# Expert blocks of 160 tokens instead of 128, with the weights held in TensorE for gate and up

## The chip, the cores and the metric

The kernel runs on one core of a Trainium2 chip. The metric is the time of one execution on the device, in microseconds; lower is better. Three timed runs of the kernel before took 2639.56 to 2641.23 us, with a median of 2639.73 us.

## What is computed

One decoder layer over 2048 tokens of 1024 numbers in float32: normalisation, one projection, a short convolution beside a causal stick-breaking attention of 8 heads, a mix and a second normalisation, and then a mixture of experts, which the change is about:

```
eidx, w = route(h, router_w, router_b)       # each token chooses 2 of 32 experts
...
    a = jnp.matmul(xblk, w_gate[e])          # tokens x 1024 by 1024 x 512
    u = jnp.matmul(xblk, w_up[e])            # tokens x 1024 by 1024 x 512
    return jnp.matmul(jax.nn.silu(a) * u, w_down[e])   # tokens x 512 by 512 x 1024
```

The 4096 choices (2048 tokens, 2 each) are spread over the experts by the data. Evaluating the reference on its inputs gives between 99 and 183 tokens for an expert. Sixteen experts have more than 128 tokens, and none has more than 183; one alone (expert 30, with 183) has more than 160. In blocks of 128 that makes 32 + 16 = 48 blocks, in blocks of 160 it makes 32 + 1 = 33.

## The kernel before

The stages follow each other with a barrier between them: `norm_input`, `project`, `attend`, `mix`, `route`, `experts`, `combine`. Each engine runs its own hand-written list of instructions, and semaphores order the engines. Nothing else schedules: an instruction that waits holds everything behind it on its engine.

`route` ranks the tokens of each expert and gives each choice a slot; slots are grouped in blocks, and each expert has at least one block. `experts` walks over the blocks in a loop over experts (`in_order`): all but the last block of an expert run the body `slot` with `following = None`, and the last one runs it with `following` set to the next expert, whose weights are then prepared beside the block's own work.

Float32 products are made from two parts each: `hi`, rounded to the format fp32r, and `lo`, the rest. A product is three matmuls: hi by hi, hi by lo, lo by hi. ScalarE makes `hi` of the weights (`high`, L1372), VectorE makes `lo` of gate and up (`low`, L1411), and GpSimd makes `lo` of down (L1346). SyncE loads the next expert's raw weights (2 MB for each of the three, L1323) as soon as the `lo` part of the current one is made.

In a block TensorE does this, in order: gate (24 matmuls, tokens stationary, 512 weight columns moving, into `gate_ps`), up in two halves (48 matmuls of 256 moving columns, into `half_ps`), turning the product back so that it has the hidden index on the partitions (4 transposes, L1482), turning the next block's tokens (8 transposes, L1454), and down (24 matmuls, turned product stationary, 512 weight columns moving, into `out_ps`). ScalarE applies the silu (L1385), VectorE multiplies gate and up (L1433), and both split the turned product (L1390, L1437).

Of the kernel before, what the change touches and what calls it, by code (L numbers as in the profile page):

```python
# [22 lines left out]
F32 = mybir.dt.float32  # L23
# [21 lines left out]
SLOT_BLOCKS = (SEQ * TOP_K + EXPERTS * P) // P  # L45
SLOTS = SLOT_BLOCKS * P
# [462 lines left out]
def attend(nc, const, w_raw, w_landed, w_out, qk_dram, v_dram, mixed_dram):  # L509
# [32 lines left out]
    with ExitStack() as ctx:  # L542
# [14 lines left out]
        head_out = [m_.sb(f"a_head_out{i}", [HEAD_DIM, BANK]) for i in range(2)]  # L557
        z_ps = [m_.ps(f"a_z_ps{i}", [P, 2, BANK]) for i in range(Z)]
# [16 lines left out]
        out_sent = [m_.sem(f"a_out_sent{i}") for i in range(2)]  # L575

        with nc.Block() as block:

            @block.sync
            def _(sp):  # L580
# [14 lines left out]
                for head in range(HEADS):  # L595
                    for group in range(TG):
                        g = TG * head + group
                        row = D_CONV + head * HEAD_DIM
                        sp.wait_ge(out_ready, g + 1)
                        sp.dma_start(mixed_dram[row:row + HEAD_DIM, group * BANK:(group + 1) * BANK],  # L600
                                     head_out[g % 2][:]).then_inc(out_sent[g % 2], 16)
                    if head + 2 < HEADS:
                        stage_in(head + 2)
                for b in range(2):
                    sp.wait_ge(out_sent[b], 16 * (TG * HEADS // 2))

            @block.gpsimd
# [435 lines left out]
def route(nc, logits, weight, position_id, first_block, more_blocks, idle_blocks, slots, raw, raw_landed, router_b,  # L1043
# [7 lines left out]
    with ExitStack() as ctx:  # L1051
# [28 lines left out]
        row_of, block_of = m.sb("r_row_of", [P, TILES]), m.sb("r_block_of", [P, TILES])  # L1080
        token = m.sb("r_token", [P, TILES])
        count_i, count = m.sb("r_count_i", [P, P], I32), m.sb("r_count", [P, P])
        row_hot = [m.sb(f"r_row_hot{k}", [P, TILES, P]) for k in range(TOP_K)]
        block_hot = [m.sb(f"r_block_hot{k}", [P, TILES, SLOT_BLOCKS]) for k in range(TOP_K)]
# [12 lines left out]
        with nc.Block() as block:  # L1097

            @block.sync
            def _(sp):  # L1100
                load_row(sp, bias[:], router_b, bias_landed)
                for w in range(3):
                    sp.dma_start(raw[w][:], first_weights[w].rearrange("(k p) n -> p k n", p=P)
                                 ).then_inc(raw_landed[w], 16)
# [6 lines left out]
            def _(pool):  # L1111
                pool.iota(falling_i[:], [[-1, GROUPS]], base=GROUPS, channel_multiplier=0).then_inc(pool_const, 1)
                pool.iota(steps_i[:], [[P, TILES]], base=0, channel_multiplier=0).then_inc(pool_const, 1)
# [8 lines left out]
                pool.memset(slots[:, SLOT_BLOCKS:], 0).then_inc(pool_const, 1)  # L1122

            @block.tensor
            def _(pe):
# [5 lines left out]
                for k in range(TOP_K):  # L1131
                    pe.wait_ge(hot_ready, k + 1)
                    for t in range(TILES):
                        mm = pe.matmul(slot_ps[:, 0:SLOT_BLOCKS], row_hot[k][:, t, :], block_hot[k][:, t, :],
# [4 lines left out]
            def _(dve):  # L1139
# [66 lines left out]
                for t in range(TILES):  # L1206
# [8 lines left out]
                step(dve.tensor_scalar(idle_blocks[:], ends[0:1, EXPERTS - 1:EXPERTS], -1.0, float(SLOT_BLOCKS),  # L1215
                                       ALU.mult, ALU.add))
# [3 lines left out]
                step(dve.tensor_scalar(ends[:], ends[:], float(P), None, ALU.mult))  # L1220
                step(dve.tensor_tensor(rank[:], rank_ps[:], before[:, 0:TILES, :], ALU.add))
                step(dve.tensor_tensor(rank[:], rank[:], ends[:].unsqueeze(1).to_broadcast(by_expert), ALU.add))
                for k in range(TOP_K):
# [3 lines left out]
                    for part_of, operand, operation in (  # L1227
                            (row_of, P - 1, ALU.bitwise_and),
                            (block_of, P.bit_length() - 1, ALU.logical_shift_right)):
                        step(dve.tensor_scalar(slot_id[:], position_id[k][:], operand, None, operation))  # L1230
                        step(dve.tensor_copy(part_of[:], slot_id[:]))
                    rows, blocks = [P, TILES, P], [P, TILES, SLOT_BLOCKS]
                    step(dve.tensor_tensor(row_hot[k][:], count[:].unsqueeze(1).to_broadcast(rows),
                                           row_of[:].unsqueeze(2).to_broadcast(rows), ALU.is_equal))
                    step(dve.tensor_tensor(block_hot[k][:], count[:, 0:SLOT_BLOCKS].unsqueeze(1).to_broadcast(blocks),
                                           block_of[:].unsqueeze(2).to_broadcast(blocks), ALU.is_equal))
                    step(dve.tensor_tensor(block_hot[k][:], block_hot[k][:],
                                           token[:].unsqueeze(2).to_broadcast(blocks), ALU.mult))
                    dve.sem_inc(hot_ready, 1)
                dve.wait_ge(slots_summed, 1)  # L1240
                step(dve.tensor_copy(slots[:, 0:SLOT_BLOCKS], slot_ps[:, 0:SLOT_BLOCKS]))


def experts(nc, const, raw, raw_landed, first_block, more_blocks, idle_blocks, slots, w_gate, w_up, w_down, h1_dram,
# [5 lines left out]

    ident = const["ident"]
    half_cols = D_EXPERT // 2
    with ExitStack() as ctx:
# [3 lines left out]
        block_slots = m.sb("e_block_slots", [P, 1], I32)  # L1261
        tokens = m.sb("e_tokens", [P, D])
        tok_tr = [m.sb(f"e_tok_tr{i}", [P, KC, P], F32R) for i in range(2)]
        gated = m.sb("e_gated", [P, D_EXPERT])
        hidden = m.sb("e_hidden", [P, D_EXPERT])
        hid_tr = [m.sb(f"e_hid_tr{i}", [P, FC, P], F32R) for i in range(2)]
        result, zero = m.sb("e_result", [P, D]), m.sb("e_zero", [P, D])
        tok_ps = m.ps("e_tok_ps", [P, KC, P])
        gate_ps = m.ps("e_gate_ps", [P, D_EXPERT])

        half_ps = [m.ps(f"e_half_ps{i}", [P, 2, half_cols]) for i in range(2)]
        up_ps = [half_ps[i][:, 0, :] for i in range(2)]
        hid_ps = [half_ps[i][:, 1, :].rearrange("p (f t) -> p f t", t=P) for i in range(2)]
        out_ps = m.ps("e_out_ps", [P, D])
# [7 lines left out]
        hid_turned, hid_hi_ready, hid_ready = m.sem("e_hid_turned"), m.sem("e_hid_hi_ready"), m.sem("e_hid_ready")  # L1282
        down_made, result_ready, result_sent = m.sem("e_down_made"), m.sem("e_result_ready"), m.sem("e_result_sent")
        zero_ready, y_cleared = m.sem("e_zero_ready"), m.sem("e_y_cleared")
        passed = [m.sem(f"e_passed{i}") for i in range(3)]
        gate, up, down = range(3)

        def part(tile, h):

            pieces = tile.shape[1] // 2  # L1290
            return tile[:, h * pieces:(h + 1) * pieces, :]

        def in_order(engine, slot):
# [5 lines left out]
            def within(block):  # L1299
                return nc.s_assert_within(block, 0, SLOT_BLOCKS - 2, skip_runtime_bounds_check_because=  # L1300
                                          "2 SEQ choices in blocks of 128 and a block for each idle expert "
                                          "are 63 blocks at most")
# [12 lines left out]
        with nc.Block() as block:  # L1315

            @block.sync
            def _(sp):
                with sp.Fori(0, EXPERTS - 1) as e:
                    at = sp.snap(e + 1)  # L1320
                    for w, source in enumerate((w_gate, w_up, w_down)):
                        sp.wait_ge(lo_ready[w], 2 * e + 2)
                        sp.dma_start(raw[w][:], source[bass.ds(at, 1), :, :].rearrange("e (k p) n -> p (e k) n", p=P)  # L1323
                                     ).then_inc(raw_landed[w], 16)
                idle = sp.value_load(idle_blocks[0:1, 0:1], min_val=1, max_val=SLOT_BLOCKS - EXPERTS)
                sp.wait_ge(zero_ready, 1)
                with sp.Fori(0, idle) as k:
                    sp.dma_start(y_dram[bass.ds(sp.snap((SLOT_BLOCKS - 1 - k) * P), P), :], zero[:]
# [360 lines left out]
```

## Time and profile before

| | |
|---|---|
| median of three timed runs | 2639.73 us |
| the profiled execution, its own time | 2644.83 us |
| its span in the profile | 2643.3 us |
| busy share of PE (matmuls) | 83% |
| busy share of DVE, ACT, POOL | 52%, 47%, 34% |
| the experts stage, from the first token transpose to the last result copy | 1525.7 to 2496.3 us |

Times in rows are counted from the start of the span. PE is TensorE's matmul side and PEld its side for weight loads; they overlap. A matmul's duration includes its passage through the array, so the pace of a stream of matmuls is read from start to start, not from the duration. A line "x2" merges two neighbours; its time runs from the start of the first to the end of the second.

### The profile page before, as it was taken

The numbers are of one execution on the slowest core, as the hardware profiler recorded it, in microseconds if no ns is written. First come the engines' busy times: TensorE is split into PE (matmuls) and PEld (weight loads), VectorE is DVE, ScalarE is ACT, GpSimd is POOL, SyncE is SP. The second block draws the span as 40 slices with busy tenths as digits, with TensorE's granted clock in tenths as the row PEclk, the third lists the DMA queues.
The fourth block names the chain that finished last, engine by engine and source line by source line (L and its number), as shares of the span: only waits on it lengthen the run. The fifth ranks groups of instructions, "written<-read, shape, count | busy, mean of one in ns | idle before, by whom it ended". The sixth has DMA issues, their size and how long they took to land. (4 is left out here: it accounts for less than half of the span.)

```text
span 2643.3 us, 34911 instructions
## 1 busy us (share of the span) xinstructions
PE 2207.0 (83%) x11980; PEld 1889.2 (71%) x11981; DVE 1387.3 (52%) x1537; ACT 1232.6 (47%) x1453; POOL 889.9 (34%) x645
## 2 busy tenths in 40 slices
PE   2599999997899999995999389999998898899700
PEld 2488888885777777774888378888887787788600
DVE  7411222222788888885665644444444545534288
ACT  3211110000788888883343055555655656655332
POOL 4200000000666666660111033342343434333276
PEclk8799999998999999997999589999999999999955
DMA  5344331112533333302332266675777878766585
GB/s 222 104 122 123 105 97 46 40 40 62 151 73 72 73 72 73 72 9 84 113 116 81 104 238 244 252 261 221 263 268 276 314 270 317 261 244 247 225 295 185
DMA packets 177259, 425.30 MB, mean 161 GB/s; under 512 B 10144, under 2 KB 42912, under 8 KB 173088
## 3 DMA queue, kind: packets, MB, share of 16 engines
q1 hardware_dynamic: 151232, 333.50, 37.8%
q0 software_dynamic: 15408, 56.11, 6.6%
q10 hardware_dynamic: 10544, 34.74, 3.3%
q8 instruction: 42, 0.69, 0.1%
q14 instruction: 33, 0.27, 0.0%
HBM read 332.03 MB, written 92.27 MB: 161 GB/s over the span
## 5 line engine op out<-in xcount | busy, mean ns | idle before, releaser
L479 PE MATMUL p_proj_ps<-h_tr,p_w_hi 128*128 128x512 f32 x1536 | 476.4, 391 | 11.8 <-DVE p_w_lo L363 11.8
L1411 DVE TENSOR_TENSOR e_w_lo<-w_raw,e_w_hi 128x2048 fp32r<-128x2048 f32 x128 | 308.7, 2454 | 294.8 <-ACT e_w_hi L1372 294.8
L625 POOL TENSOR_TENSOR a_share<-a_share,a_left 128x512 f32<-128x512 f32 (+2 forms) x320 | 331.7, 1041 | 209.8 <-DVE a_left L690 201.2
L1372 ACT CAST e_w_hi<-w_raw 128x2048 fp32r<-128x2048 f32 x192 | 356.0, 1907 | 91.3 <-PEq L74 54.6
L1346 POOL TENSOR_TENSOR e_w_lo<-w_raw,e_w_hi 128x2048 fp32r<-128x2048 f32 x64 | 300.0, 4711 | 230.1 <-ACT e_w_hi L1372 230.1
L479 PEld LDWEIGHTS p_proj_ps<-h_tr,p_w_hi 128*128 128x128 f32 x1536 | 288.7, 189 | 71.9 <-issue 12.4
L479 PE MATMUL p_proj_ps<-h_tr,p_w_lo 128*128 128x512 f32 x768 | 299.9, 391 | 0.0
L1462 PE MATMUL e_half_ps<-e_w_hi,e_tok_tr 128*128 128x256 f32 x1536 | 280.2, 281 | 0.0
L1462 PE MATMUL e_out_ps<-e_w_hi,e_hid_tr 128*128 128x512 f32 x768 | 265.7, 418 | 0.0
L690 DVE TENSOR_TENSOR_SCAN a_left<-a_keep,a_left,a_zero_ps 128x513 f32<-128x513 f32 x192 | 239.9, 1270 | 26.4 <-ACT a_keep L671 26.4
L1462 PE MATMUL e_gate_ps<-e_w_hi,e_tok_tr 128*128 128x512 f32 x768 | 250.7, 398 | 2.4 <-DVE e_tok_tr L1416 2.4
L1462 PEld LDWEIGHTS e_half_ps<-e_w_hi,e_tok_tr 128*128 128x128 f32 x1536 | 239.1, 188 | 2.2
L1462 PE MATMUL e_half_ps<-e_w_lo,e_tok_tr 128*128 128x256 f32 x768 | 215.7, 281 | 0.0
L753 PE MATMUL a_tr_ps<-ident,a_share 128*128 128x128 f32 x1088 | 160.0, 275 | 33.4 <-DVE a_wts_lo L700 31.0
L320 POOL DMA_DIRECT2D p_w_raw<-w_in_in x25 | 22.3, 893 | 476.6 <-DVE p_w_lo L363 447.4
L1462 PEld LDWEIGHTS e_out_ps<-e_w_hi,e_hid_tr 128*128 128x128 f32 x768 | 153.4, 200 | 38.7
L1462 PEld LDWEIGHTS e_gate_ps<-e_w_hi,e_tok_tr 128*128 128x128 f32 x768 | 145.2, 189 | 38.0 <-issue 2.8
L753 PEld LDWEIGHTS a_tr_ps<-ident,a_share 128*128 128x128 f32 x1088 | 122.4, 140 | 64.1 <-issue 28.1
L479 PEld LDWEIGHTS p_proj_ps<-h_tr,p_w_lo 128*128 128x128 f32 x768 | 144.8, 189 | 30.6
L664 ACT ACTIVATE a_share<-a_z_ps 128x1024 f32<-128x1024 f32 (+1 forms) x160 | 153.5, 959 | 18.7 <-PE a_z_ps L741 18.7
L1462 PE MATMUL e_out_ps<-e_w_lo,e_hid_tr 128*128 128x512 f32 x384 | 157.9, 411 | 0.0
L671 ACT ACTIVATE a_keep<-a_z_ps 128x1024 f32<-128x1024 f32 (+1 forms) x160 | 156.2, 976 | 0.0
(217 smaller groups left out, 3989.3 us busy)
## 6 DMA issues: line engine op xcount, KB each, us to landing
w_raw<-w_gate_in SPq DMA_DIRECT2D x32, 2048.0 KB, 10.3
w_raw<-w_up_in SPq DMA_DIRECT2D x32, 2048.0 KB, 11.5
w_raw<-w_down_in SPq DMA_DIRECT2D x32, 2048.0 KB, 8.6
y_scratch<-e_result ACTq DMA_DIRECT2D x48, 512.0 KB, 7.6
qk_scratch<-p_qk_out SPq DMA_DIRECT2D x32, 512.0 KB, 3.7
p_w_raw<-w_in_in POOLq DMA_DIRECT2D x25, 512.0 KB, 4.8
n_rows<-x_in SPq DMA_DIRECT2D x4, 2048.0 KB, 16.9
h_scratch<-n_rows SPq DMA_DIRECT2D x16, 512.0 KB, 2.6
```

The source lines that it names most:

```text
L320: pool.dma_start(w_raw[parity][:], w_in[:, bass.ds(col, P)].rearrange("(k p) c -> p k c", p=P)).then_inc(w_landed[parity], 16)
L479: last = pe.matmul(proj_ps[tg][:], w[parity][:, k, :], h[:, k, tg * BANK:(tg + 1) * BANK], start=n == 0, stop=n == len(terms) - 1)
L625: pool.tensor_tensor(share_now, share_now, left[n % E_BUFS][:, i, after], ALU.mult).then_inc(weighted, 1)
L664: act.activation(share[n % S_BUFS][:, :, 0:w], z_ps[n % Z][:, :, 0:w], ACT.Sigmoid).then_inc(share_ready, 1)
L671: act.activation(keep[n % K_BUFS][:, :, 0:w], z_ps[n % Z][:, :, 0:w], ACT.Sigmoid, scale=-1.0).then_inc(keep_ready, 1)
L690: dve.tensor_tensor_scan(left[n % E_BUFS][:, i, 0:w][:, ::-1], keep[n % K_BUFS][:, i, 0:w][:, ::-1], zero_ps[:, 0:1].to_broadcast([P, w]), ...
L753: mm = pe.transpose(tr_ps[i][:, kt, :], share[n % S_BUFS][:, i, kt * P:(kt + 1) * P], const["ident"][:])
L1346: pool.tensor_tensor(part(lo[down], h), part(raw[down], h), part(hi[down], h).bitcast(F32), ALU.subtract).then_inc(lo_ready[down], 1)
L1372: act.copy(part(hi[w], h), part(raw[w], h)).then_inc(hi_ready[w], 1)
L1411: dve.tensor_tensor(part(lo[w], h), part(raw[w], h), part(hi[w], h).bitcast(F32), ALU.subtract).then_inc(lo_ready[w], 1)
L1462: mm = pe.matmul(out, stationary[a][:, k, :], b[w][:, k, cols], start=k == 0 and a == 0 and b is hi, stop=k == pieces - 1 and a == 1)
```

## The change

The blocks become 160 tokens, handled as two halves of 80. For gate and up the operands change places: a 128-column piece of a weight is stationary, and the 160 tokens move. The result then has the hidden index on the partitions already, so the 4 transposes of the product go away. For down the product is stationary, 80 tokens at a time, and 512 columns of weights move; four parts (two halves by two banks) make up a block. Tokens are turned in three groups (12 transposes ahead of down, 4 in the middle of it). Weights are loaded, split and waited for in quarters or halves. The result rows that no block writes were zeroed by SyncE at the end of the experts stage; now SyncE zeroes all 9280 rows in `attend`, three writes of 128 rows behind each store of a head's group until the 73 writes are out. In `route` the slot's number is split by 80, in other steps of VectorE.

```diff
-SLOT_BLOCKS = (SEQ * TOP_K + EXPERTS * P) // P
+HALF = 80
+BLOCK = 2 * HALF
+SLOT_BLOCKS = SEQ * TOP_K // BLOCK + EXPERTS + 1
...
+        zero_row = m_.sb("a_zero_row", [P, D])
...
+                        sp.wait_ge(zero_row_ready, 1)
+                        for row, rows in clears[per_group * g:per_group * (g + 1)]:
+                            sp.dma_start(y_dram[row:row + rows, :], zero_row[0:rows, :]).then_inc(y_cleared, 16)
...
+                pool.memset(zero_row[:], 0.0).then_inc(zero_row_ready, 1)
...
-                def product(out, stationary, w, expert, pieces, h, cols):
-
-                    pe.wait_ge(lo_ready[w], 2 * expert + h + 1)
-                    for k in range(h * pieces // 2, (h + 1) * pieces // 2):
-                        for a, b in ((0, hi), (0, lo), (1, hi)):
-                            mm = pe.matmul(out, stationary[a][:, k, :], b[w][:, k, cols],
-                                           start=k == 0 and a == 0 and b is hi, stop=k == pieces - 1 and a == 1)
+                def from_tokens(out, w, block, expert, h):
+
                     for k in range(KC):
+                        if h == 0 and k % 2 == 0:
+                            pe.wait_ge(lo_ready[w], QUARTERS * expert + k // 2 + 1)
+                        if h == 0 and w == gate and k in (0, 3, 6):
+                            pe.wait_ge(tok_ready, 3 * block + k // 3 + 1)
+                        for i in range(2):
+                            cols = slice((2 * h + i) * P, (2 * h + i + 1) * P)
+                            for n, (weights, part) in enumerate(((hi, 0), (hi, 1), (lo, 0))):
+                                mm = pe.matmul(out[:, i, 0:BLOCK], weights[w][:, k, cols], tok_tr[part][:, k, :],
+                                               start=k == 0 and i == 0 and n == 0, stop=k == KC - 1 and i == 1 and n == 2)
                     return mm
...
+                def down_part(block, expert, c):
+                    half, bank = PARTS[c]
+
+                    pe.wait_ge(row_copied, 4 * block + max(0, c - 2) + 1)
+                    for f in range(FC):
+                        if c == 0:
+                            pe.wait_ge(lo_ready[down], QUARTERS * expert + f + 1)
+                            if f % 2 == 0:
+                                pe.wait_ge(hid_ready, 2 * block + f // 2 + 1)
+                        for n, (part, weights) in enumerate(((0, hi), (0, lo), (1, hi))):
+                            mm = pe.matmul(out_ps[c % 3][0:HALF, :], hid[part][:, f, half * HALF:(half + 1) * HALF],
+                                           weights[down][:, f, bank * BANK:(bank + 1) * BANK],
+                                           start=f == 0 and n == 0, stop=f == FC - 1 and n == 2)
+                    mm.then_inc(down_made, 1)
...
                 def slot(block, expert, following):
                     for h in range(2):
+                        from_tokens(gate_ps[h], gate, block, expert, h).then_inc(gate_made, 1)
                     for h in range(2):
+                        if h == 1:
+                            pe.wait_ge(gated_ready, 2 * block + 1)
+                        from_tokens(up_ps[h], up, block, expert, h).then_inc(up_made, 1)
+                    turn_tokens(block + 1, 0)
+                    turn_tokens(block + 1, 1)
+                    for c in range(len(PARTS)):
+                        down_part(block, expert, c)
+                        if c == 2:
+                            turn_tokens(block + 1, 2)
```

TensorE, at the join between up and down of a block, before. The names `e_half_ps` and `e_out_ps` are the sums of up and of down; the number behind the names is partitions by moving columns; ISA and REGISTER_ALU are waits and their arithmetic:

```order
L1462 MATMUL e_half_ps<-e_w_lo,e_tok_tr 128x256
L1462 MATMUL e_half_ps<-e_w_hi,e_tok_tr 128x256
L1479 ISA
L1482 MATMUL e_half_ps<-ident,e_hidden 128x128 x2
L1452 ISA
L1454 MATMUL e_tok_ps<-ident,e_tokens 128x128 x8
L1479 REGISTER_ALU
L1482 MATMUL e_half_ps<-ident,e_hidden 128x128 x2
L1462 MATMUL e_out_ps<-e_w_hi,e_hid_tr 128x512
```

And the same place of the changed kernel, where `e_mid_ps` holds the sums of gate and up, and `e_hid` is the split product:

```order
L1523 MATMUL e_mid_ps<-e_tok_tr,e_w_hi 128x160 x2
L1523 MATMUL e_mid_ps<-e_tok_tr,e_w_lo 128x160
L1503 ISA
L1509 MATMUL e_tok_ps<-ident,e_tokens 128x80 x12
L1530 ISA
L1537 MATMUL e_out_ps<-e_w_hi,e_hid 80x512
L1537 MATMUL e_out_ps<-e_w_lo,e_hid 80x512
L1537 MATMUL e_out_ps<-e_w_hi,e_hid 80x512 x2
L1537 MATMUL e_out_ps<-e_w_lo,e_hid 80x512
```

The transposes of the product are gone, 12 of the 16 token transposes stand ahead of down, and the matmuls of gate and up move 160 columns each.

VectorE, in the last block of an expert (with a following one), before:

```order
L1411 TENSOR_TENSOR e_w_lo<-w_raw,e_w_hi 128x2048
L1429 ISA
L1432 ISA
L1433 TENSOR_TENSOR e_hidden<-e_half_ps,e_gated 128x256
L1432 REGISTER_ALU
L1433 TENSOR_TENSOR e_hidden<-e_half_ps,e_gated 128x256
L1437 TENSOR_TENSOR e_hid_tr<-e_half_ps,e_hid_tr 128x256 x2
```

And of the changed kernel:

```order
L1447 TENSOR_TENSOR e_w_lo<-w_raw,e_w_hi 128x1024
L1459 ISA
L1461 TENSOR_TENSOR e_hidden<-e_mid_ps,e_gated 128x320
L1466 TENSOR_TENSOR e_hid<-e_hidden,e_hid 128x320
L1446 REGISTER_ALU
L1447 TENSOR_TENSOR e_w_lo<-w_raw,e_w_hi 128x1024
L1446 REGISTER_ALU
L1447 TENSOR_TENSOR e_w_lo<-w_raw,e_w_hi 128x1024
L1459 REGISTER_ALU
L1461 TENSOR_TENSOR e_hidden<-e_mid_ps,e_gated 128x320
L1466 TENSOR_TENSOR e_hid<-e_hidden,e_hid 128x320
```

In both, splits of the next expert's gate weights stand ahead of the product that TensorE needs for down; in the changed kernel they are cut in quarters, and the product in halves between them.

## Rows read from the trace of the kernel before

**Rows 1.** The page: PE's busy time, and the granted clock in 40 slices.

```profile
PE 2207.0 (83%) x11980; PEld 1889.2 (71%) x11981; DVE 1387.3 (52%) x1537; ACT 1232.6 (47%) x1453; POOL 889.9 (34%) x645
PEclk8799999998999999997999589999999999999955
```

**Rows 2.** Busy time in attention and in the experts stage; last PEclk, DMA share, GB/s.

```profile
675.00:1195.00 520.00, 471.44 (x2965) 408.96 (x2965) 420.78 (x503) 427.50 (x659) 326.49 (x313) 1.00 0.28 69
1525.70:2496.30 970.60, 910.13 (x5192) 794.01 (x5192) 439.97 (x368) 560.21 (x477) 356.51 (x162) 0.96 0.72 261
```

**Rows 3.** Groups of the experts stage by line: busy us, mean ns | idle before.

```profile
L1462 PE MATMUL e_half_ps<-e_w_hi,e_tok_tr 128*128 128x256 f32 x1536 | 280.2, 281 | 0.0
L1462 PE MATMUL e_out_ps<-e_w_hi,e_hid_tr 128*128 128x512 f32 x768 | 265.7, 418 | 0.0
L1462 PE MATMUL e_gate_ps<-e_w_hi,e_tok_tr 128*128 128x512 f32 x768 | 250.7, 398 | 2.4 <-DVE e_tok_tr L1416 2.4
L1462 PEld LDWEIGHTS e_half_ps<-e_w_hi,e_tok_tr 128*128 128x128 f32 x1536 | 239.1, 188 | 2.2
L1454 PE MATMUL e_tok_ps<-ident,e_tokens 128*128 128x128 f32 x392 | 57.9, 297 | 6.7 <-DMA e_tokens<-h_scratch,e_block_slots 6.7
L1482 PE MATMUL e_half_ps<-ident,e_hidden 128*128 128x128 f32 x192 | 41.7, 302 | 57.8 <-DVE e_hidden L1433 57.8
L1372 ACT CAST e_w_hi<-w_raw 128x2048 fp32r<-128x2048 f32 x192 | 356.0, 1907 | 91.3 <-PEq L74 54.6 <-DMA w_raw<-w_gate_in 36.7
L1411 DVE TENSOR_TENSOR e_w_lo<-w_raw,e_w_hi 128x2048 fp32r<-128x2048 f32 x128 | 308.7, 2454 | 294.8 <-ACT e_w_hi L1372 294.8
L1346 POOL TENSOR_TENSOR e_w_lo<-w_raw,e_w_hi 128x2048 fp32r<-128x2048 f32 x64 | 300.0, 4711 | 230.1 <-ACT e_w_hi L1372 230.1
L1233 DVE TENSOR_TENSOR r_row_hot<-r_count,r_row_of 128x2048 f32<-128x2048 f32 x2 | 4.6, 2292 | 0.1
```

**Rows 4.** PE in order of time, within gate: start, duration, instruction.

```profile
1557.62 0.40 PE L1462 MATMUL e_gate_ps<-e_w_lo,e_tok_tr 128*128 128x512 f32 x1
...
1558.32 0.40 PE L1462 MATMUL e_gate_ps<-e_w_lo,e_tok_tr 128*128 128x512 f32 x1
```

**Rows 5.** PE in order of time, within up.

```profile
1562.06 0.28 PE L1462 MATMUL e_half_ps<-e_w_lo,e_tok_tr 128*128 128x256 f32 x1
...
1562.41 0.28 PE L1462 MATMUL e_half_ps<-e_w_lo,e_tok_tr 128*128 128x256 f32 x1
```

**Rows 6.** PE: transposes of tokens, and the router's matmuls of 32 moving columns.

```profile
1546.96 1.04 PE L1454 MATMUL e_tok_ps<-ident,e_tokens 128*128 128x128 f32 x8
...
1259.97 1.87 PE L1036 MATMUL m_logit_ps<-m_router,m_h_tr 128*128 128x32 f32 x16
```

**Rows 7.** Weight loads in attention, after a pause and behind a 128-column matmul (fp32r).

```profile
675.75 0.19 PEld L738 LDWEIGHTS a_z_ps<-a_keys,a_q_hi 128*128 128x128 f32 x1 [0.16 <-ACT a_keep L671]
675.86 0.19 PEld L738 LDWEIGHTS a_z_ps<-a_keys,a_q_lo 128*128 128x128 f32 x1
...
676.10 0.19 PEld L738 LDWEIGHTS a_z_ps<-a_keys,a_q_hi 128*128 128x128 f32 x1
676.21 0.19 PEld L738 LDWEIGHTS a_z_ps<-a_keys,a_q_lo 128*128 128x128 f32 x1
```

**Rows 8.** PE at the same place: the 128-column matmul and its two followers.

```profile
676.10 0.22 PE L741 MATMUL a_z_ps<-a_hidden,a_ident 128*128 128x128 f32 x1
676.16 0.33 PE L738 MATMUL a_z_ps<-a_keys,a_q_hi 128*128 128x256 f32 x1
676.33 0.28 PE L738 MATMUL a_z_ps<-a_keys,a_q_lo 128*128 128x256 f32 x1
```

**Rows 9.** VectorE in the first block: the split that the product stands behind.

```profile
1540.38 5.92 DVE L1411 TENSOR_TENSOR e_w_lo<-w_raw,e_w_hi 128x2048 fp32r<-128x2048 f32 x1 [5.30 <-ACT e_w_hi L1372]
```

**Rows 10.** DMA issues of the experts stage: KB each, median us to landing.

```profile
y_scratch<-e_result ACTq DMA_DIRECT2D x48, 512.0 KB, 7.6
y_scratch<-e_zero SPq DMA_DIRECT2D x16, 512.0 KB, 13.7
```

More of the change, by code:

```diff
@@ L1226, in _ @@
                     step(dve.tensor_copy(position_id[k][:], position[k][:]))
[L1227 to L1232, printed above, removed]
@@ L1255, in experts @@
     ident = const["ident"]
-    half_cols = D_EXPERT // 2
+    QUARTERS = 4
+    TURNS = ((0, 3), (3, 6), (6, KC))
+    PARTS = [(half, bank) for half in range(2) for bank in range(2)]
     with ExitStack() as ctx:
@@ L1300, in within @@
                 return nc.s_assert_within(block, 0, SLOT_BLOCKS - 2, skip_runtime_bounds_check_because=
-                                          "2 SEQ choices in blocks of 128 and a block for each idle expert "
-                                          "are 63 blocks at most")
+                                          "2 SEQ choices in blocks of 160 and a block for each idle expert "
+                                          "are 57 blocks at most")
             with engine.Fori(0, EXPERTS - 1) as expert:
@@ L1378, in _, with high @@
[L1378 to L1396 removed]
+                def high(w, expert, q):
+                    if q % 2 == 0:
+                        act.wait_ge(raw_landed[w][q // 2], 16 * expert + 16)
+                    act.copy(quarter(hi[w], q), quarter(raw[w], q)).then_inc(hi_ready[w], 1)
@@ new lines, in rows_out @@
+                def rows_out(block, c):
+                    half, bank = PARTS[c]
+                    if c == 0:
+                        act.wait_ge(result_sent, 16 * block + 16)
+                    act.wait_ge(down_made, 4 * block + c + 1)
+                    act.copy(result[:, half, bank * BANK:(bank + 1) * BANK], out_ps[c % 3][0:HALF, :]
+                             ).then_inc(row_copied, 1)
+                for q in range(QUARTERS):
+                    high(gate, 0, q)
+                for g in range(3):
+                    high_tokens(0, g)
@@ L1397, in slot @@
                     if following is not None:
-                        high(down, following)
-                    row = act.snap(block * P)
-                    act.wait_ge(result_ready, block + 2)
-                    act.dma_start(y_dram[bass.ds(row, P), :], result[:]).then_inc(result_sent, 16)
+                        for q in range(1, QUARTERS):
+                            high(down, following, q)
                 blocks = in_order(act, slot)
@@ L1419, in _, with low @@
-                dve.memset(zero[:], 0.0).then_inc(zero_ready, 1)
-                low(gate, 0, 0)
-                low(gate, 0, 1)
-                low_tokens(0)
-                low(up, 0, 0)
-                low(up, 0, 1)
+                def low(w, expert, q):
+                    dve.wait_ge(hi_ready[w], QUARTERS * expert + q + 1)
+                    dve.tensor_tensor(quarter(lo[w], q), quarter(raw[w], q), quarter(hi[w], q).bitcast(F32),
+                                      ALU.subtract).then_inc(lo_ready[w], 1)
@@ L1426, in slot @@
+                for q in range(QUARTERS):
+                    low(gate, 0, q)
+                for g in range(3):
+                    low_tokens(0, g)
+                for q in range(QUARTERS):
+                    low(up, 0, q)
                 def slot(block, expert, following):
@@ L1466, in _, with turn_tokens @@
-                turn_tokens(0)
+                def turn_tokens(block, g):
+                    first, last = TURNS[g]
+                    if g == 0:
+                        pe.wait_ge(gathered, 32 * block + 32)
+                    if g == 2:
+                        pe.wait_ge(tok_ready, 3 * block + 1)
+                    for k in range(first, last):
+                        for half in range(2):
+                            at = (k - first) * BLOCK + half * HALF
+                            mm = pe.transpose(tok_ps[g % 2][:, at:at + HALF], tokens[:, half, k * P:(k + 1) * P],
+                                              ident[0:HALF, 0:HALF])
+                    mm.then_inc(tok_turned, 1)
```

285 lines of the change are left out of this document (146 added, 139 removed).

## The prediction

> **What bounds the kernel now.** I read the page first: TensorE is busy 83% of the span, no other engine over 52% [rows 1]. Then I cut out the stage that changes. The experts stage takes 970.6 us, 37% of the span; PE shows 910 us of busy time in it, ACT 560, DVE 440, POOL 357 [rows 2]. The reader is to see that nothing but TensorE can be the bound there, so the change is worth what it does to TensorE's list of work. Durations of matmuls overlap, so I take the pace from start to start. Gate, 512 moving columns: three matmuls lie between 1557.62 and 1558.32 (one row of two is left out there), 0.233 us each [rows 4]. Up, 256 moving columns: three in 1562.06 to 1562.41, 0.1175 us each [rows 5]. Both are 0.455 to 0.459 ns a column: at these widths the columns set the pace. Token transposes: eight in 1.04 us, less the last one's 0.27, over seven steps, 0.11 us each [rows 6].
>
> A block of 128 then costs 24 x 0.233 (gate) + 48 x 0.1175 (up) + 24 x 0.233 (down) + 12 x 0.11 (transposes) = 5.59 + 5.64 + 5.59 + 1.32 = 18.14 us, and 48 blocks 870.9 us. TensorE stood 57.8 + 6.7 + 2.4 = 66.9 us [rows 3]. That leaves 32.8 us of the 970.6. The stage's mean granted clock is 0.96, so up to 0.04 x 970.6 = 39 us went to stretches at the lower level (1.2 GHz); the account closes.
>
> **The change part by part.**
>
> *Fewer blocks.* 33 instead of 48, from the counts above. If a block cost the same, this would save 272 us. It does not.
>
> *Gate and up.* A block has 2 products x 4 column pieces x 8 depth pieces x 3 parts = 192 matmuls of 160 columns, where it had 24 of 512 and 48 of 256. In columns that is 30,720 against 24,576 a block, so 1.01 million against 1.18 million in all: by columns a saving. But each matmul loads its own weights: up has as many loads as matmuls, 1536 in the hi row, although two of every three in a row share their stationary part [rows 3]. So the number of loads matters: 72 a block become 192, 3456 in all become 6336. What does a load cost when no 256 columns hide it? No row has 160 columns, so I bound it.
>  - After a pause of TensorE, two fp32r loads start 0.11 us apart (675.75, 675.86) with nothing streaming ahead of the first [rows 7]. The second can start only once the first has given up its place, so a load takes 0.11.
>  - The 128-column fp32r matmul at 676.10 and the 256-column one after it together take 676.10 to 676.33 = 0.23 us [rows 8]. The second is worth 0.1175, which leaves 0.11 for 128 columns. By columns it would be 0.058. The next load starts at 676.21, again 0.11 later [rows 7].
>  - The router's matmuls, with 32 moving columns, keep a pace of (1.87 - 0.28)/15 = 0.106, and transposes with 128 keep 0.11 [rows 6]. Four times the columns, the same pace: this is the price of the load.
>
> So the pace is the larger of load and columns: 0.11 against 160 x 0.459 ns = 0.0734. I take 0.11; below it 0.106 is possible (the 32-column row), above it 0.1175 (the 256-column row, whose columns alone would give no less). Gate and up: 192 x 0.11 = 21.12 us a block, against 11.23.
>
> The Trainium skill says the same of the load ("TensorE: Matmul & The Clock Gate", section LDWEIGHTS (loading the stationary operand)): the time goes with the number of columns loaded, columns over 1.2, which for 128 is 107 ns. By it, the sum below would be 19 us less. The same page (section Back-to-back issue gap) speaks against this forecast, with some 81 ns for a pair of load and matmul at 128 columns; the rows here show 110 ns for fp32r. What 81 ns would make of the time stands with the first rival.
>
> *Down.* Two halves of 80 rows each need all 512-column matmuls: 4 parts x 4 x 3 = 48 at 0.233 = 11.18 us, against 5.59. A stationary tile of 80 columns streams the same 512.
>
> *Transposes.* 16 token transposes a block, none of the product: 16 x 0.11 = 1.76 us against 1.32. Their stationary side still has 128 columns.
>
> Sum for a block: 21.12 + 11.18 + 1.76 = 34.06 us; 33 blocks make 1124.0. TensorE's work grows by 253.1 us.
>
> *Waits that go.* The 57.8 us are 16 waits, in the blocks of experts that have only one: VectorE's product stands behind a split of the next expert's weights [rows 9], and these arrived late. A block now lasts 34 us, and 6 MB of weights an expert at the 261 GB/s of [rows 2] need about 24, so they arrive in time. Besides, 12 transposes (1.3 us) and the six matmuls of down's first two depth pieces (1.4 us) stand between up and the second half of the product. That half needs one multiply, one cast and one subtract. I let the 57.8 us go, and with them the falls of the clock behind them; of the 32.8 us I keep 3, for the start of the stage. The 6.7 and 2.4 us at its start stay.
>
> *The other engines.* A block now costs ScalarE 12 quarter casts (6 x 1.907 = 11.4 us) and some 6 us beside; VectorE 4 x 2.454 = 9.8 and some 4; GpSimd 2 x 4.71 = 9.4 and two gathers [rows 3]. All lie beside 34 us of TensorE. If that cover were gone, ScalarE's 17 us would be the next bound, far below. The last quarter of down's split ends some 11 us into a block and is needed after 22.
>
> *Zeroing.* 16 writes of 512 KB, hidden in the experts stage [rows 10], become 73 in attention, 38 MB, where the DMA engines are 0.28 busy and move 69 GB/s [rows 2]. Over those 520 us that adds about 73 GB/s, well under the 261 GB/s that the experts stage carries. The queue they stand in is SyncE's: the store of a head's rows stands behind at most three writes, and VectorE waits for the store of two groups back; a head's inputs are fetched two heads ahead. I price it at nothing; 16 such writes landed in 13.7 us each while the queue was full [rows 10], so if one group in four made VectorE wait that long, 8 x 13.7 = 110 us would be the upper end. One GpSimd memset at the start of attention costs about 1 us.
>
> *Route.* The one-hot tables grow from 256 to 312 columns for each of 16 tiles, twice; at 2292 ns for 2048 elements [rows 3] that is 2 x 896 x 1.12 ns = 2 us.
>
> **Sum.** Stage after: 1124.0 + 9.1 + 3 = 1136.1, against 970.6: +165.5. With 3 for attention and route: +168.5. The profiled execution took 2644.8 us, so it would take 2813; it stood 5.1 above the median of the runs, which gives 2808 us.
>
> **The rivals.**
> 1. *Loads hide behind columns after all.* Then the pace is 0.0734, a block 14.1 + 11.2 + 1.8 = 27.0 us, and the whole 6336 x 0.0366 = 232 us less than forecast: 2576 us, faster by 2.4%. It decides at the pace where 6336 loads save the 168.5 us: 0.11 - 0.0266 = 0.083 us. For it: TensorE can load while it streams, as it does under 256 columns. Against it: the three rows above, all at 0.106 to 0.11. With the skill's 81 ns it would come to 2808 - 6336 x 0.029 = 2624. 8 in 100.
> 2. *Narrow fp32r matmuls stream slower.* The 0.11 of the 128-column one is also two clocks a column. Then 160 cost 0.1375: 6336 x 0.0275 = 174 more, 2982 us. Against it: its duration, 0.22, is 0.06 below the 256-column one's 0.28 [rows 8], as it should be at one clock. 5 in 100.
> 3. *The product still comes late.* Splits and late weights keep VectorE behind in each block with a following expert: 32 x 3.6 (57.8/16) = 115 us, 2923; at half that price, 2866. The cover above speaks against it. 4 in 100.
> 4. *The clock falls.* If 1.2 GHz were granted through gate and up, a load-bound block would cost 21 us more, 33 blocks 697, about 3500. Attention, full of transposes and short matmuls, was granted 1.00 [rows 2]. 3 in 100.
>
> **How the numbers follow.** The forecast has 80 in 100. Its bounds: 0.106 gives 2808 - 25 = 2783; 0.1175 gives 2808 + 48 = 2856, and 1 us of small waits a block another 33, 2889. To hold 8 in 10 the range also takes in the third rival: 2780 to 2930. Changes under 0.2% (5 us) can't be told from none. Faster has the first rival's 8, less 1 for the pace near 0.083, which is the same; the rest is slower.
>
> **What would show it.** The changed profile should have 33 result writes, 6336 matmuls of 160 columns at a start-to-start pace of 0.11 us in gate and up, with PEld as dense; 1584 of 512 columns at 0.233; a block of about 34 us; no wait of PE for the product; a clock near 1.00 in the stage; attention unchanged within 3 us. I am wrong if the pace is under 0.083, or if PE waits for VectorE or the DMA in each block.

## The result, and the profile after

| | before | after |
|---|---|---|
| median | 2639.64 us (2639.11 to 2641.23, 4 runs) | 2821.36 us (2817.22 to 2824.2, 4 runs) |
| ratio to before | | 1.0686, interval 1.0668 to 1.0705 |
| span of the profiled execution | 2643.3 us | 2819.7 us |
| experts stage | 1525.7 to 2496.3: 970.6 us | 1525.8 to 2665.8: 1140.0 us |
| from there to the end of the span | 147.0 us | 153.9 us |

The changed kernel is 6.9% slower. The forecast was 2808 us, in a range of 2780 to 2930. The stage was forecast at 1136.1 us and took 1140.0. Of the 13 us between 2808 and 2821, 8 are in the spans and 5 are not: the forecast took 5.1 us off because the profiled execution before stood that far above its median, and the one after stands on its own (2821.25 us). The page of the changed kernel, against [rows 1] (busy time of the engines, the granted clock in 40 slices) and with the groups and issues of the stage, which answer to [rows 3, 10]:

```profile
PE 2427.9 (86%) x15252; PEld 2094.3 (74%) x15253; DVE 1366.8 (48%) x1658; ACT 1208.5 (43%) x1725; POOL 935.7 (33%) x715
PEclk9999999997999999989976799999999999999955
L1523 PE MATMUL e_mid_ps<-e_tok_tr,e_w_hi 128*128 128x160 f32 x4224 | 726.8, 279 | 5.3 <-issue 5.3
L1537 PE MATMUL e_out_ps<-e_w_hi,e_hid 128*80 128x512 f32 x1056 | 343.5, 396 | 0.0
y_scratch<-a_zero_row SPq DMA_DIRECT2D x72, 512.0 KB, 5.3
y_scratch<-e_result ACTq DMA_DIRECT2D x33, 640.0 KB, 8.6
```

The clock's digits rise to 9 only two slices into the stage. No wait of PE stands ahead of down any more (0.0 us); the 5.3 us at L1523 are one wait, ahead of the first block. Now the stretches, with the columns of [rows 2]: attention, the whole stage, most of its first block, a thousand microseconds of its middle, and the part after it.

```profile
675.00:1195.00 520.00, 471.50 (x2965) 409.05 (x2965) 420.92 (x503) 427.64 (x659) 326.97 (x314) 1.00 0.46 142
1525.80:2665.80 1140.00, 1133.53 (x8464) 1001.89 (x8464) 416.80 (x486) 535.77 (x746) 399.08 (x230) 0.98 0.61 208
1534.20:1580.00 45.80, 45.77 (x212) 44.54 (x213) 10.05 (x13) 11.27 (x15) 10.01 (x4) 0.50 0.43 141
1600.00:2600.00 1000.00, 1000.00 (x7611) 881.75 (x7610) 380.60 (x442) 487.37 (x677) 361.16 (x207) 1.00 0.65 222
2665.80:2819.70 153.90, 0.00 (x0) 0.00 (x0) 113.67 (x128) 39.57 (x49) 97.92 (x81) 0.51 0.64 233
```

Three things are to be seen. In the middle of the stage PE has no idle time at all, at full clock: the stage is TensorE's list of work and nothing else. The first block is as busy, but at a granted clock of 0.50, that is 1.2 GHz. And attention is what it was, although the DMA engines move 142 GB/s there instead of 69.

The pace, from PE in order of time: gate, then the transposes and down of one block, and the start of the next group of transposes.

```profile
1699.82 0.28 PE L1523 MATMUL e_mid_ps<-e_tok_tr,e_w_lo 128*128 128x160 f32 x1
...
1701.49 0.27 PE L1523 MATMUL e_mid_ps<-e_tok_tr,e_w_lo 128*128 128x160 f32 x1
...
1711.99 1.00 PE L1509 MATMUL e_tok_ps<-ident,e_tokens 80*128 80x80 f32 x12
1712.79 0.43 PE L1537 MATMUL e_out_ps<-e_w_hi,e_hid 128*80 128x512 f32 x1
...
1721.13 0.44 PE L1509 MATMUL e_tok_ps<-ident,e_tokens 80*128 80x80 f32 x4
```

Between the first two rows lie 15 matmuls: 1.67 / 15 = 0.111 us each, for 160 columns. Down has 36 matmuls from 1712.79 to 1721.13: 0.232 us each. The twelve transposes take 1.00 us; less some 0.23 for the last one's own passage that is 0.07 each, not 0.11. A block is then 192 x 0.1113 = 21.4, 48 x 0.2317 = 11.1 and about 1.1 for transposes: 33.6 us. From the start of the second block at 1589.79 to the end of the stage at 2665.8 there are 32 blocks, (2665.8 - 1589.8) / 32 = 33.6 us each; the account closes without any wait.

The first block takes from 1534.23 to 1589.79, 55.6 us instead of 33.6. PE at its start, in its gate, 40 us later in its down, and at the start of the second block:

```profile
1534.23 0.71 PE L1523 MATMUL e_mid_ps<-e_tok_tr,e_w_hi 128*128 128x160 f32 x2 [5.28 <-issue]
...
1539.65 0.41 PE L1523 MATMUL e_mid_ps<-e_tok_tr,e_w_hi 128*128 128x160 f32 x1
1539.86 0.41 PE L1523 MATMUL e_mid_ps<-e_tok_tr,e_w_lo 128*128 128x160 f32 x1
...
1579.01 1.05 PE L1537 MATMUL e_out_ps<-e_w_hi,e_hid 128*80 128x512 f32 x2
1579.86 0.54 PE L1537 MATMUL e_out_ps<-e_w_lo,e_hid 128*80 128x512 f32 x1
1580.23 0.63 PE L1537 MATMUL e_out_ps<-e_w_hi,e_hid 128*80 128x512 f32 x2
1580.70 0.39 PE L1537 MATMUL e_out_ps<-e_w_lo,e_hid 128*80 128x512 f32 x1
...
1589.79 0.35 PE L1523 MATMUL e_mid_ps<-e_tok_tr,e_w_hi 128*128 128x160 f32 x2
```

The 160-column matmuls start 0.21 us apart, twice 0.11, and the 512-column ones 0.43 apart (1.28 for three, from 1577.30 to 1578.58 and on to 1579.86). From 1580.2 on three take 0.70. So all of gate and up of this block, the twelve transposes and the first eight matmuls of down ran at 1.2 GHz, and that costs 22 us. In the kernel before the clock was up much earlier:

```profile
1530.00:1534.00 4.00, 3.85 (x9) 3.08 (x10) 3.43 (x3) 4.00 (x3) 0.00 (x0) 0.50 1.03 384
1534.00:1538.00 4.00, 4.00 (x19) 3.23 (x19) 1.08 (x1) 3.29 (x4) 3.76 (x1) 0.95 0.84 262
```

Last, the end of the stage. Issues and first instructions of the next one, after:

```profile
2664.86 0.90 POOL L1347 DMA_INDIRECT e_tokens<-h_scratch,e_block_slots  x1 [0.30 <-issue]
...
2665.94 0.33 ACTq L1433 DMA_DIRECT2D y_scratch<-e_result  x1
...
2677.43 1.28 ACT L1624 ACT_TABLE_LOAD   x1 [11.67 <-PEq L77]
```

GpSimd issues a gather of tokens for a block that never comes, 1.1 us ahead of the last result write, and the barrier opens 11.5 us after that write. Before, the last gather was issued 6.0 us ahead of the last result write, and the next stage began 4.3 us behind that write:

```profile
2491.44 0.95 POOL L1339 DMA_INDIRECT e_tokens<-h_scratch,e_block_slots  x1 [0.81 <-POOL e_block_slots L1336]
...
2497.44 0.34 ACTq L1401 DMA_DIRECT2D y_scratch<-e_result  x1
...
2501.77 1.28 ACT L1558 ACT_TABLE_LOAD   x1 [4.50 <-PEq L74]
```

### The profile page after: what moved, and what is told of

It is laid out like the page before. It is cut to its first block and busy times, and to the rows that moved or that the text cites. A ratio compares the mean times of both kernels' runs of the same rounds, so it can differ in the third digit from the quotient of the medians.

```text
span 2819.7 us, 42197 instructions
## 1 busy us (share of the span) xinstructions
PE 2427.9 (86%) x15252; PEld 2094.3 (74%) x15253; DVE 1366.8 (48%) x1658; ACT 1208.5 (43%) x1725; POOL 935.7 (33%) x715
## 5 line engine op out<-in xcount | busy, mean ns | idle before, releaser
L1523 PE MATMUL e_mid_ps<-e_tok_tr,e_w_hi 128*128 128x160 f32 x4224 | 726.8, 279 | 5.3 <-issue 5.3
L1523 PEld LDWEIGHTS e_mid_ps<-e_tok_tr,e_w_hi 128*128 128x128 f32 x4224 | 659.4, 196 | 9.8 <-issue 5.5
L1523 PE MATMUL e_mid_ps<-e_tok_tr,e_w_lo 128*128 128x160 f32 x2112 | 588.8, 279 | 0.0
L1447 DVE TENSOR_TENSOR e_w_lo<-w_raw,e_w_hi 128x1024 fp32r<-128x1024 f32 x256 | 304.3, 1221 | 412.3 <-ACT e_w_hi L1381 411.9
L1523 PEld LDWEIGHTS e_mid_ps<-e_tok_tr,e_w_lo 128*128 128x128 f32 x2112 | 414.5, 196 | 0.0
L1381 ACT CAST e_w_hi<-w_raw 128x1024 fp32r<-128x1024 f32 x384 | 380.6, 1052 | 0.0
L1537 PE MATMUL e_out_ps<-e_w_hi,e_hid 128*80 128x512 f32 x1056 | 343.5, 396 | 0.0
L1354 POOL TENSOR_TENSOR e_w_lo<-w_raw,e_w_hi 128x1024 fp32r<-128x1024 f32 x128 | 302.1, 2409 | 5.3 <-ACT e_w_hi L1381 1.8
L1537 PEld LDWEIGHTS e_out_ps<-e_w_hi,e_hid 128*80 128x80 f32 x1056 | 157.1, 149 | 82.1 <-issue 0.9
L1537 PE MATMUL e_out_ps<-e_w_lo,e_hid 128*80 128x512 f32 x528 | 208.7, 395 | 0.0
```

The costliest lines, as they stand in the source:

```text
L1354: pool.tensor_tensor(quarter(lo[down], q), quarter(raw[down], q), quarter(hi[down], q).bitcast(F32), ALU.subtract).then_inc(lo_ready[down], 1)
L1381: act.copy(quarter(hi[w], q), quarter(raw[w], q)).then_inc(hi_ready[w], 1)
L1447: dve.tensor_tensor(quarter(lo[w], q), quarter(raw[w], q), quarter(hi[w], q).bitcast(F32), ALU.subtract).then_inc(lo_ready[w], 1)
L1523: mm = pe.matmul(out[:, i, 0:BLOCK], weights[w][:, k, cols], tok_tr[part][:, k, :], start=k == 0 and i == 0 and n == 0, stop=k == KC - 1 a ...
L1537: mm = pe.matmul(out_ps[c % 3][0:HALF, :], hid[part][:, f, half * HALF:(half + 1) * HALF], weights[down][:, f, bank * BANK:(bank + 1) * BANK],
```

## The experiments

Each time stands against the kernel before run beside it: 2642.85 us for the first four, 2642.57 us for the last three.

### Half the moving columns

Each matmul of gate and up moves 80 columns and not 160. If loads set the pace, nothing changes; if columns do, it falls. The unused columns of the sums are zeroed once, ahead of the stage's first block.

```diff
-mm = pe.matmul(out[:, i, 0:BLOCK], weights[w][:, k, cols], tok_tr[part][:, k, :],
+mm = pe.matmul(out[:, i, 0:HALF], weights[w][:, k, cols], tok_tr[part][:, k, 0:HALF],
```

> The changed kernel with gate and up moving 80 token columns instead of 160 (the second half of each block's tokens is left out of gate and up, its product is zero). Theory load: each matmul waits for its own weight load, so the pace stays at 0.11 us and the time at 2821 us within 10. Rival columns: the changed kernel's pace is set by its 160 columns (as it would be if narrow fp32r matmuls streamed at two clocks a column), so half the columns take half the time: 6336 x 0.056 = 355 us less, about 2466 us.

Measured: 3398.56 us in one run. Neither theory gave that. The weight loads of gate and up, first at full clock and then at half, in the same block:

```profile
1642.24 0.30 PEld L1526 LDWEIGHTS e_mid_ps<-e_tok_tr,e_w_hi 128*128 128x128 f32 x2
...
1642.58 0.30 PEld L1526 LDWEIGHTS e_mid_ps<-e_tok_tr,e_w_hi 128*128 128x128 f32 x2
...
1650.02 0.55 PEld L1526 LDWEIGHTS e_mid_ps<-e_tok_tr,e_w_hi 128*128 128x128 f32 x2
...
1650.66 0.55 PEld L1526 LDWEIGHTS e_mid_ps<-e_tok_tr,e_w_hi 128*128 128x128 f32 x2
```

Three loads lie between each two rows. At full clock that is 0.34 / 3 = 0.113 us, with half the columns: the load is the price, as forecast. At half clock it is 0.64 / 3 = 0.213. And the half clock comes back in every block. Two stretches and the stage (columns as above):

```profile
1596.00:1632.00 36.00, 36.00 (x168) 34.76 (x168) 9.17 (x12) 8.48 (x12) 5.37 (x3) 0.50 0.42 147
1632.50:1645.00 12.50, 12.50 (x75) 9.31 (x73) 3.41 (x4) 7.09 (x10) 4.43 (x4) 1.00 0.43 140
1526.00:3243.00 1717.00, 1710.82 (x8464) 1557.00 (x8464) 419.45 (x486) 540.88 (x746) 395.22 (x230) 0.63 0.41 138
```

PE is as busy in the first stretch (36.00 of 36) as in the second. The first is a block's gate and up, with 80 columns a load, and the first microseconds of its down; the clock rises while down's 512 columns stream. The second is the rest of down and the start of the next block's gate, in which the clock falls again. So the fourth rival, which had 3 in 100, is real at 80 columns, and its price is of the right size: it put 697 us on gate and up at 1.2 GHz in all blocks, and this run, which gets part of each block back at full clock, took 577 us more than the changed kernel. At 160 it shows in the first block alone.

### One and a half times the moving columns

240 columns a matmul: the first 80 tokens, three times.

```diff
+mm = pe.matmul(out[:, i, 0:3 * HALF], weights[w][:, k, cols],
+               tok_tr[part][:, k, 0:HALF].unsqueeze(1).to_broadcast([P, 3, HALF]),
```

> The changed kernel with gate and up moving 240 columns instead of 160: the first 80 tokens of the block three times over, so gate and up of the second half repeat those of the first. Theory load: 240 columns take 240 x 0.459 ns = 0.110 us, just what a load takes, so the pace goes to 0.1125 to 0.118 at most and the time to 2821 to 2856 us. Rival columns: half as many columns again cost 6336 x 0.056 = 355 us more, about 3176 us.

Measured: 2813.95 us in one run, 7 us below the changed kernel. PE within gate, three matmuls from row to row:

```profile
1690.01 0.39 PE L1523 MATMUL e_mid_ps<-e_tok_tr,e_w_hi 128*128 128x240 f32 x2
...
1690.35 0.39 PE L1523 MATMUL e_mid_ps<-e_tok_tr,e_w_hi 128*128 128x240 f32 x2
...
1690.68 0.39 PE L1523 MATMUL e_mid_ps<-e_tok_tr,e_w_hi 128*128 128x240 f32 x2
```

0.67 / 6 = 0.112 us for 240 columns: the second rival (two clocks a column) is refuted, and the columns between 160 and 240 are nearly free: a block takes 33.87 us instead of 33.60, which is 8.7 us over 32 blocks. The clock rose in the first block's gate here:

```profile
1526.00:1546.00 20.00, 11.28 (x67) 10.80 (x68) 8.53 (x9) 9.45 (x13) 10.84 (x7) 0.56 0.91 290
1546.50:1569.00 22.50, 22.50 (x178) 20.32 (x177) 11.38 (x13) 9.83 (x14) 0.96 (x1) 1.00 0.44 155
```

The changed kernel was at 0.50 until 1580. With 80, 160 and 240 columns over the same load, one kernel falls to 1.2 GHz in each block, one is slow to leave it, and one leaves it some 36 us earlier. The first block takes 36.8 us for 55.6; less those 8.7 us, and less 3.1 us by which this stage's first matmul is later, that is the 7 us. The place is no accident of one run: two more traces with 160 columns (the next experiment and the one with the zeroing doubled) change their pace at 1581.9 and 1576.6, each 46 us after the first matmul of gate and in down's first part.

### The last transposes one part earlier

The third group of token transposes stands behind down's first part instead of its third, so that the token buffers come free earlier, and with them the last gather.

```diff
-                        if c == 2:
+                        if c == 0:
```

> The changed kernel with the third group of token transposes behind the first part of down instead of the third, so that the gather for the block after next is issued 5.6 us earlier. Theory gather: the 7 us that the changed kernel lost between the last result copy and the start of combine are the wait for the last gather (8.6 us to land), so the gap of 11.7 us shrinks by 4 to 6 us and the time to about 2816 us. Rival: the gap has another cause and stays at 11 to 12 us; the time stays at 2821, or rises by up to 17 us if the turned tokens' bank is not free yet (0.5 us a block).

Measured: 2816.59 us (2813.26 to 2818.82, 4 runs), ratio 1.0657 (1.064 to 1.0675) against 1.0686 (1.0668 to 1.0705) for the changed kernel. The medians differ by 4.8 us; the intervals overlap a little, so the end of the stage carries the argument:

```profile
2661.53 0.90 POOL L1347 DMA_INDIRECT e_tokens<-h_scratch,e_block_slots  x1 [0.30 <-issue]
...
2668.14 0.33 ACTq L1433 DMA_DIRECT2D y_scratch<-e_result  x1
...
2673.67 1.28 ACT L1624 ACT_TABLE_LOAD   x1 [5.70 <-PEq L77]
```

The gather is issued 6.6 us ahead of the last result write, and the next stage begins 5.5 us behind that write instead of 11.5. The next stage keeps its distance from the last gather: it begins 12.1 us after that issue here, 12.6 in the changed kernel (10.3 before, with one gather of 128 rows). So the gather is the cause of most of the 6.9 us which the part after the stage had grown by.

### The kernel before, with its own order mended

The forecast let a wait of 57.8 us go because blocks get longer. It can also be taken away in the old form: the splits of the next expert's gate move behind the block's own product.

```diff
                     act.activation(gated[:], gate_ps[:], ACT.Silu).then_inc(gated_ready, 1)
-                    if following is not None:
-                        high(gate, following)
...
                     high_tokens(block + 1)
                     if following is not None:
+                        high(gate, following)
                         high(up, following)
...
-                    if following is not None:
-                        low(gate, following, 0)
                     dve.wait_ge(gated_ready, block + 1)
...
                     low_tokens(block + 1)
                     if following is not None:
+                        low(gate, following, 0)
                         low(gate, following, 1)
```

> The kernel before, with the splits of the next expert's gate weights moved behind the block's own product and token work on ScalarE and VectorE (nothing else changed). Theory order: the 57.8 us of waits for the product and the falls of the clock behind them (33 us) come from work queued ahead, not from TensorE's work, so the old form without them takes 2640 minus 60 to 85, about 2565 us, and the changed kernel loses more than 250 us against its fair rival. Rival transfer: weights of experts with one block arrive late whatever the order, and TensorE waits at gate instead: 2640 within 15 us.

Measured: 2584.84 us (2582.02 to 2588.78, 4 runs), ratio 0.9788 (0.9771 to 0.9804): 2.1% faster than before (2.0 to 2.3%), 8.4% faster than the changed kernel, and the fastest version run here. It is 58 us, a little less than the 60 to 85 that were expected, and the changed kernel loses 237 us against it and not more than 250. Its stage, and what PE waited for in it (us, times, longest):

```profile
1522.70:2433.90 911.20, 892.37 (x5192) 768.76 (x5192) 422.97 (x368) 559.08 (x477) 391.30 (x162) 1.00 0.77 279
```

```profile
PE e_out_ps L1460 <- POOL e_w_lo L1346: 7.5, 14, 0.6
PE e_half_ps L1480 <- DVE e_hidden L1430: 7.4, 6, 2.6
```

The wait for the product falls from 57.8 [rows 3] to 7.4 us with 512- and 256-column matmuls. The clock's mean in the stage rises from 0.96 [rows 2] to 1.00. Against this kernel the new form costs 1140.0 - 911.2 = 228.8 us; the forecast had TensorE's work grow by 253.1, and by the measured block it grows by 33 x 33.6 - 870.9 = 238; the rest is what each stage spends beside that work, 31 us in the changed kernel and 40 here. Of the 57.8 us of waits that the change recovered, 50.4 can be had without it; the 7.5 us for down's split are new.

### The zeroing, twice

Each write of zeros in attention is issued a second time, into a spare tensor (`qk_dram2` in the code).

```diff
                             sp.dma_start(y_dram[row:row + rows, :], zero_row[0:rows, :]).then_inc(y_cleared, 16)
+                            sp.dma_start(qk_dram2[row:row + rows, :], zero_row[0:rows, :]).then_inc(y_cleared, 16)
```

> The changed kernel with every zeroing write of attention made twice, the second time into a spare tensor: 146 writes of 512 KB instead of 73. Theory free: the writes lie in DMA time that attention leaves over, so doubling them moves the time by under 4 us from 2821. Rival: the writes already hold up attention (stores of a head's rows behind them, heads fetched late); then 73 more cost at least what the first 73 did, over 8 us.

Measured: 2820.19 us (2817.2 to 2823.47, 4 runs), ratio 1.0682 (1.0661 to 1.0703), against 1.0686 for the changed kernel. Another 38 MB cost nothing that can be measured, and in the changed kernel itself, with the first 38, the experts stage begins when it did before (1525.8 against 1525.7).

### Blocks of 144

More blocks of fewer columns: 39 instead of 33, each with the same 192 loads. The constants that split the slot's number in `route` change with it (left out here).

```diff
-HALF = 80
+HALF = 72
```

> The changed kernel with blocks of 144 tokens (two halves of 72): 39 blocks instead of 33, each matmul of gate and up moving 144 columns. Theory load: a block costs 33.6 us whatever its tokens, so six more blocks cost 202 us: 3023 us, if the granted clock holds. Rival columns: a block's gate and up shrink with its tokens to 0.9 of theirs, 6336 x 0.0111 less, and the six blocks cost 190: about 2940 us. Rival clock: with 144 columns behind each load the clock falls in blocks after the first, as it did with 80; each block at the lower level costs up to 21 us more, over 3100 us.

Measured: 3019.61 us in one run. The load theory gave 3023. PE in gate and up, three matmuls from row to row, 0.112 us each:

```profile
1700.83 0.39 PE L1523 MATMUL e_mid_ps<-e_tok_tr,e_w_hi 128*128 128x144 f32 x2
...
1701.16 0.39 PE L1523 MATMUL e_mid_ps<-e_tok_tr,e_w_hi 128*128 128x144 f32 x2
```

The start of the second block, and the last matmul of the stage:

```profile
1590.76 0.34 PE L1523 MATMUL e_mid_ps<-e_tok_tr,e_w_hi 128*128 128x144 f32 x2
...
2862.26 0.40 PE L1537 MATMUL e_out_ps<-e_w_hi,e_hid 128*72 128x512 f32 x1
```

Between them lie 38 blocks: (2862.3 - 1590.8) / 38 = 33.46 us each, where one of 160 takes 33.59 by the same rows of the changed kernel ((2664.8 - 1589.8) / 32). The 0.13 us are about what the 16 transposes save (0.062 us each with 72 columns). The price is by the block and not by the token, as the load theory says.

### Two loads instead of three

Gate and up in two matmuls of 240 columns each (hi and lo weights with the first 80 tokens three times).

```diff
-for n, (weights, part) in enumerate(((hi, 0), (hi, 1), (lo, 0))):
+for n, weights in enumerate((hi, lo)):
```

> The changed kernel with two matmuls of 240 columns in the place of three of 160 in gate and up: the same 480 columns on two loads. It leaves the low part of the tokens out, and moves the first 80 tokens three times. Theory load: 4224 loads at 0.111 us in the place of 6336 take 235 us off the 2814 us of the run with 240 columns, so about 2580 us. Rival columns: 480 columns cost what they cost, 2821 us.

Measured: 2631.18 us in one run; expected 2580. The columns of gate and up stay the same (2 x 240 against 3 x 160), and 2112 loads are gone: 2112 x 0.111 = 235 us. Against the changed kernel, with as many moving columns, the time falls by 190 us, where the columns as the price would give nothing. The sum is made from the 240-column kernel, whose matmuls are the same: 2813.95 - 235 = 2579. The rest is a wait that had not been there:

```profile
PE e_out_ps L1538 <- DVE e_hid L1466: 52.4, 30, 1.8
```

2579 + 52.4 = 2631, and the account closes. The loads are priced right, and a fixed price for each pair of load and matmul, whatever they hold, isn't the reason: token transposes are such pairs too and follow each other in 0.07 us. And the third rival (the product comes late) appears as soon as gate and up get 7 us a block shorter: the splits on VectorE then no longer fit ahead of down.

## Why the prediction held, and where it was off

**What bounds it.** That TensorE alone sets the stage held: 1000.00 us busy of 1000 after. One row was placed wrongly. The wait of 6.7 us for tokens [rows 3] ends at 1525.7, where the stage's window begins, so it was no part of the 970.6 us; the rest of the account before is then 39.5 us and not 32.8, just what a mean clock of 0.96 over 970.6 us allows. In the forecast of the stage after, the 9.1 us kept for its start are, by luck, near the 8.5 measured (1525.76 to 1534.23): the 6.7 lie ahead of the stage there too, and in their place stand 2.6 us of transposes and an idle stretch of 5.3 us ahead of the first matmul of gate, for which the trace names no wait.

**Gate and up, 0.11 us a load.** Held: 0.111 to 0.113 with 80, 144, 160 and 240 columns at full clock, and 235 us for 2112 loads taken away (183 in the time and 52 in new waits). The two bounds, 0.106 and 0.1175, lay on both sides. This is the term that decided the sign: 6336 loads against 168.5 us. By the same term the rule in the Trainium skill ("TensorE: Matmul & The Clock Gate", section LDWEIGHTS (loading the stationary operand)), the columns loaded over 1.2, gives 107 ns; the changed kernel's 111 ns at full clock agree within 4%, and at half clock the traces show 213 ns. The 81 ns a pair that speak for the first rival (same page, section Back-to-back issue gap) don't appear in these fp32r streams.

**One of its three supports did not hold.** The forecast read the same 0.11 us of a transpose with 128 moving columns as the price of a load [rows 6]. With 80 moving columns a transpose takes 0.07, although its stationary side is as wide. 0.07 / 80 and 0.11 / 128 are both 0.86 to 0.88 ns a column, so the price of a float32 transpose goes with its moving columns here, or with the partitions of its operands, which fell from 128 to 80 with them; no run parts the two. So that row was no evidence for the load, and the term "16 x 0.11 = 1.76 us" was mis-sized: about 1.1 us. What is left (the pair of loads after a pause, the 128-column matmul behind it, and the router's 32-column ones, whose operands are float32 and not fp32r) was enough. Block: 33.6 us against 34.06, which is 15 us less over 33.

**Down.** 0.232 against 0.233: held. 80 stationary columns stream 512 at the same pace as 128 did.

**The clock.** "I keep 3, for the start of the stage" failed: the first block lost 22 us. The forecast reasoned that the clock falls behind waits, and that without waits it recovers. The kernel before recovers at 1534; here TensorE has no pause from 1534 on and is left at 1.2 GHz until down has begun, 46 us later. The experiments with 80 and 240 columns show that it goes with how many columns each load serves; by what measure the clock is granted they don't show. With it the first block's 3 us are 22, and by luck the two errors almost cancel: 1136.1 - 15 + 19 = 1140. The fourth rival deserved more than 3 in 100: its argument against it, attention's clock of 1.00 [rows 2], came from another mixture of work.

**The product in time.** Held for this kernel: no wait. But its reason ("a block now lasts 34 us") is a close one, since a block 7 us shorter brings 52.4 us of it back. And the credit was misplaced: the kernel before gets rid of all but 7.4 us of the same wait by a change of order.

**The other engines, zeroing, route.** Zeroing at nothing held, as the doubled writes bear out; the transfer rate rose from 69 to 142 GB/s, by the 73 forecast. The "3 for attention and route" was 0: the stage begins at 1525.8 against 1525.7.

**What was not foreseen.** The part after the stage grew by 6.9 us. The gather for a block past the last is issued in both kernels, before 6.0 us ahead of the last result write (2491.44 against 2497.44), after 1.1 us ahead of it, since its buffer is held until the middle of down, and two gathers of 80 rows took 8.6 us each to land (median) where one of 128 took 4.5. The sum then reads 168.5 + 3.9 (stage) + 6.9 (end) - 3 (ahead of it) = 176.3, and the spans differ by 176.4.

## What to carry to other kernels

Count weight loads before columns: in fp32r with 128 stationary columns a load costs 0.11 us at full clock, and up to 240 moving columns lie under it almost for nothing (0.27 us a block from 160 to 240), so a change of operand roles that saves columns but multiplies loads can lose. Hold a rewrite against the old form with its waits mended, not against the old form as it stands: here 58 us, as much as the waits that the rewrite was credited with, could be had by moving two pieces of code. And price the start of a stage at the clock it is granted there, for as long as a trace of the same kind of stream shows it.

## What the runs showed of the hardware that was not expected

 - A stream in which TensorE never pauses can still be granted 1.2 GHz. With 80 moving columns for each load of 128 the stage's mean was 0.63, and the kernel took 3398.56 us although it moved half the columns. With 160 columns it stayed at the low level until 1580, with 144 until 1580 too, with 240 until 1543.5, and never fell back in any of the three.
 - The load doubles with the clock: 0.113 us at 2.4 GHz, 0.213 at 1.2.
 - Float32 transposes cost 0.11 us with 128 moving columns on 128 partitions and 0.07 with 80 on 80, though each loads 128 stationary columns, while fp32r matmuls of 80 to 240 columns all cost 0.11.
